# Leaving out TensorE's stand-in products at three layer norms of a two-layer streaming encoder

## The chip, the cores and the metric

The kernel runs as one program on the 8 NeuronCores of one Trainium2 chip. The metric is the device time in microseconds (us) of the slowest core. The cores do not talk to each other: each computes its own tokens from its own inputs, and the host puts the pieces together. Four cores (0, 2, 4, 6) carry the prompt, core 5 the sample; the other three run the same instructions on blank inputs.

## What is computed

Two layers, each a token mixer and a squared-ReLU MLP, and after each of these four sub-layers a layer norm of the scaled residual:

```python
def layer_norm(x, g, b):
    xf = x.astype(jnp.float32)
    mu = jnp.mean(xf, axis=-1, keepdims=True)
    var = jnp.mean(jnp.square(xf - mu), axis=-1, keepdims=True)
    return ((xf - mu) * lax.rsqrt(var + LN_EPS) * g + b).astype(x.dtype)

for i in range(DEPTH):                       # DEPTH = 2
    mix = ssd_mixer(x, ...) if i % 2 == 0 else chunk_mlp_mixer(x, ...)
    x = layer_norm(DN_ALPHA * x + mix, ln1_g[i], ln1_b[i])
    x = layer_norm(DN_ALPHA * x + sq_relu_ffn(x, ffn_w1[i], ffn_w2[i]), ln2_g[i], ln2_b[i])
```

The model width is 1024, the hidden width of the MLP 4096. Everything is float32.

## The kernel before, in words

**Work and staging.** A core owns 128 tokens (`OWN`) and, for the first layer's recurrent mixer, sees 384 earlier ones. The weights are one stream of 240 units of 128 x 1024 numbers (512 KB each). SyncE issues their loads into a ring of 20 buffers (`wraw`) and, from the second part on, 7 more (`wider`), each as soon as TensorE has finished the unit that held the buffer (`unit_done`). A float32 product is made of three products of rounded parts: ScalarE rounds a unit (`wh`, line 939), VectorE subtracts to get the rest (`wlow`, line 1160), and TensorE multiplies high by high, low by high and high by low (line 587, `tokens_unit`). So the three engines run down the same stream, ScalarE and VectorE a few units (`LEAD`) ahead of TensorE.

**A layer norm.** The order on each engine is written out by hand. The last units before a norm are done in column pieces (`last_units`, line 629), so that VectorE can begin on the first half of the row. VectorE (`layer_norm`, from line 1367) adds the residual (line 1379, and line 1393 for the last quarter), takes the statistics (lines 1384 and 1397), centres the row and multiplies by the gain (line 1410), and with the inverse deviation (ScalarE line 1077, VectorE line 1416) finishes the normed columns `xn` piece by piece (line 1424). The pieces are 1, 1, 2, 2 and 2 blocks of 128 columns (`CHUNKS`). TensorE turns each piece (`turn_normed`, line 816: a transpose of 128 x 128), ScalarE rounds it to `nh` (line 1085), VectorE makes the rest `nl`, and the next stage's products begin with the first turned piece (`normed_units`).

**What TensorE does while VectorE works on the row.** `norm_rows(n, warm)`, line 799, first spreads the gain and the shift of norm n over the partitions: four products of a 96-row selector with 512 columns (`row`, line 797), whose results VectorE reads. Then it issues `warm` more of the same products into a PSUM bank that nobody reads before it is written again:

```python
        for _ in range(warm):
            row(0 if n else 7, first)
```

These are the stand-ins. Norms 0 and 2 (those after the mixers) have `WARM_NORM` = 7 of them, called from `ffn` at line 832. Norm 1 has `WARM_NORM - 2` = 5, since two products that are needed (`spread_bias(0, ...)`, which spread a bias) follow there; they wait for VectorE's last residual addition. Norm 3 is the last; it has none. At the program's start there is another set of stand-ins, `WARM_START` = 14 products of 128 x 128 (`keep_warm`, line 651).

Of the kernel before, what the change touches and what calls it, by code (L numbers as in the profile page):

```python
# [53 lines left out]
SLOTS = 6  # L54
LEAD = 4
MID = 4
WARM_START, WARM_NORM = 14, 7


def held(n):  # L60
# [433 lines left out]
def tensor_program(pe, m, A):  # L494
# [300 lines left out]
    def row(bank, r, alone=True):  # L795

        return mm(m.ps[:, bank, :], m.sel[0:ROWS_K, r:r + 1].to_broadcast([ROWS_K, P]), m.rows[0:ROWS_K, :], start=True, stop=alone)  # L797

    def norm_rows(n, warm):

        first = R_NORM + 4 * n
        for h in range(2):
            last = row(2 + h, first + h)
        last.then_inc(S["norm_gain"], 1)
        for h in range(2):
            last = row((6 if n else 4) + h, first + 2 + h)
        last.then_inc(S["norm_shift"], 1)
        for _ in range(warm):
            row(0 if n else 7, first)
# [51 lines left out]
        for b in range(2):  # L861
            row(2 * h + b, first + b, alone=False)

    norm_rows(1, WARM_NORM - 2)
    pe.wait_ge(S["res_ready"], 3 * 2)
    spread_bias(0, R_BIAS + 4)
    for h in range(2):
# [660 lines left out]
def encoder_program(nc, A):  # L1528
    with ExitStack() as ctx:
        m = Memory(nc, ctx)  # L1530
        block = ctx.enter_context(nc.Block())

        @block.sync
        def _(eng):
            sync_program(eng, m, A)

        @block.gpsimd
        def _(eng):
            pool_program(eng, m, A)

        @block.scalar
        def _(eng):
            scalar_program(eng, m, A)

        @block.tensor
        def _(eng):
            tensor_program(eng, m, A)

        @block.vector
        def _(eng):  # L1550
            vector_program(eng, m, A)
# [116 lines left out]
```

## Time and profile before

| | |
|---|---|
| median of the runs | 534.16 us (3 runs, 532.99 to 563.37) |
| the profiled execution, its own time | 533.05 us |
| its span on the slowest core (core 4) | 531.3 us |
| spans of the eight cores | 529.7 to 531.3 us |
| mean granted TensorE clock of the cores | 0.996 to 0.999 |
| TensorE busy (PE) | 518.1 us, 98% of the span |
| VectorE (DVE), ScalarE (ACT), GpSimd (POOL) busy | 465.6, 370.7, 116.9 us |

The span is from the first to the last instruction of a core; the time of an execution is 1.75 us more than the longest span. PE is TensorE's products, PEld its loads of the stationary operand, which run beside the products. The end of a product is modelled: products issued one behind the other overlap in the rows, so a group of n of them is read by its length and its count. The granted clock is a share of the full 2.4 GHz; 0.50 is the lower level, 1.2 GHz.

### The profile page before, as it was taken

What the parts mean: (1) busy time and instruction counts of PE and PEld (TensorE: products, weight loads), DVE (VectorE), ACT (ScalarE), POOL (GpSimd) and SP (SyncE); (2) the same over time, 40 slices, a digit from 0 to 9 for tenths busy, and PEclk for the clock granted to TensorE, in tenths of its full rate; (3) what the DMA queues carried; (4) which work ended last, traced back from release to release, by engine and by line L of the source; (5) the groups of instructions that cost most, each with busy time, mean ns of one, the idle gap of its engine ahead of it and who ended that gap; (6) DMA issues with size and microseconds to landing.
All of it is one profiled execution on the core that took longest, in us unless ns stands there. A gap on an engine that the chain in (4) does not pass through costs nothing.

```text
span 531.3 us, 7517 instructions; the slowest of 8 cores (529.7 to 531.3 us)
## 1 busy us (share of the span) xinstructions
PE 518.1 (98%) x2615; PEld 435.6 (82%) x2615; DVE 465.6 (88%) x679; ACT 370.7 (70%) x501; POOL 116.9 (22%) x144
## 2 busy tenths in 40 slices
PE   8999999999999999999999999999999999999995
PEld 7788889898989898877788888888778888888884
DVE  4698969797979797999999897989999899989796
ACT  5595656565656565776599788839767839979780
POOL 1084643434343434223140000020100020000000
PEclk9999999999999999999999999999999999999998
DMA  8799934343434443499999999999999999999911
GB/s 246 201 315 334 349 138 133 126 134 124 136 122 124 136 140 119 127 299 334 342 312 333 347 331 312 348 338 309 343 334 311 332 342 336 323 336 341 318 60 39
DMA packets 38612, 133.18 MB, mean 251 GB/s; under 512 B 5248, under 2 KB 5760, under 8 KB 38512
## 3 DMA queue, kind: packets, MB, share of 16 engines
q1 hardware_dynamic: 37696, 130.04, 75.3%
q0 software_dynamic: 880, 2.67, 1.9%
q8 instruction: 21, 0.34, 0.3%
q14 instruction: 15, 0.12, 0.1%
HBM read 130.55 MB, written 2.15 MB: 250 GB/s over the span
## 4 chain that ended last, share of the span: by engine, by line
PE 79%; DVE 13%; DMA 3%; SPq 2%; issue 2%; POOL 1%; ACT 0%; DVEq 0%; ACTq 0%; POOLq 0%
PE ps L587 40%; PE ps L511 20%; DVE wlow L1160 7%; PE ps L569 3%; DMA mask<-mask 3%; PE ps L553 2%; PE ps L629 2%; PE ps L734 2%; DVE acc L1206 2%; PE ps L797 2%; PE ps L827 1%; PE ps L711 1%; PE ps L747 1%; POOL mv L428 1%; DVE wider_low L1160 1%
## 5 line engine op out<-in xcount | busy, mean ns | idle before, releaser
L1160 DVE TENSOR_TENSOR wlow<-wraw,wh 128x1024 fp32r<-128x1024 f32 x188 | 220.8, 1227 | 6.3 <-ACT wh L939 6.2
L939 ACT ACTIVATE wh<-wraw 128x1024 fp32r<-128x1024 f32 x190 | 191.6, 1064 | 16.5 <-PE ps L629 7.8
L511 PE MATMUL ps<-xs,wh 128*128 128x512 f32 x384 | 94.0, 394 | 0.0
L511 PEld LDWEIGHTS ps<-xs,wh 128*128 128x128 f32 x384 | 71.2, 188 | 15.2 <-DVE xs L1166 0.2
L1206 DVE SCALAR_TENSOR_TENSOR acc<-raw,conv_w,acc 128x512 f32<-128x512 f32 (+1 forms) x96 | 62.9, 656 | 3.0 <-ACT acc L969 0.4
L587 PE MATMUL ps<-wh,nh 128*128 128x512 f32 x192 | 60.3, 397 | 0.8 <-ACT nh L1085 0.8
L587 PE MATMUL ps<-wh,nl 128*128 128x512 f32 x192 | 59.0, 391 | 0.0
L1160 DVE TENSOR_TENSOR wider_low<-wider,wh 128x1024 fp32r<-128x1024 f32 x48 | 56.4, 1222 | 2.3 <-ACT wh L939 2.1
L587 PE MATMUL ps<-wh,kh 128*128 128x512 f32 x176 | 56.4, 393 | 0.0
L587 PE MATMUL ps<-wh,kl 128*128 128x512 f32 x176 | 55.7, 389 | 0.0
L939 ACT ACTIVATE wh<-wider 128x1024 fp32r<-128x1024 f32 x49 | 49.4, 1066 | 8.4 <-PE ps L587 5.0
L511 PE MATMUL ps<-xs,wlow 128*128 128x512 f32 x192 | 48.6, 389 | 0.0
L587 PE MATMUL ps<-wlow,kh 128*128 128x512 f32 x139 | 44.5, 393 | 2.0 <-DVE wlow L1160 2.0
L511 PEld LDWEIGHTS ps<-xs,wlow 128*128 128x128 f32 x192 | 36.0, 188 | 7.5
L587 PE MATMUL ps<-wlow,nh 128*128 128x512 f32 x136 | 42.1, 391 | 0.0
L587 PEld LDWEIGHTS ps<-wh,nl 128*128 128x128 f32 x192 | 35.8, 188 | 7.6
L587 PEld LDWEIGHTS ps<-wh,nh 128*128 128x128 f32 x192 | 34.9, 188 | 7.6 <-issue 1.2
L428 POOL TENSOR_SCALAR mv<-upto,da_h 128x128 fp32r<-128x128 f32 x32 | 27.5, 875 | 51.3 <-PE ps L722 36.6
L587 PEld LDWEIGHTS ps<-wh,kl 128*128 128x128 f32 x176 | 33.0, 188 | 7.0
L986 ACT ACTIVATE act<-acc 128x512 f32<-128x512 f32 x24 | 15.2, 631 | 32.9 <-DVE acc L1206 32.9
L587 PEld LDWEIGHTS ps<-wh,kh 128*128 128x128 f32 x176 | 32.6, 188 | 6.3
L587 PEld LDWEIGHTS ps<-wlow,kh 128*128 128x128 f32 x139 | 26.0, 188 | 9.5 <-DVE wlow L1160 4.2
(188 smaller groups left out, 759.0 us busy)
## 6 DMA issues: line engine op xcount, KB each, us to landing
wraw<-wstream SPq DMA_DIRECT2D x191, 512.0 KB, 17.9
wider<-wstream SPq DMA_DIRECT2D x49, 512.0 KB, 18.2
xr<-x SPq DMA_DIRECT2D x8, 256.0 KB, 6.7
h<-ssm_in POOLq DMA_DIRECT2D x8, 128.0 KB, 5.5
out_ssm_out<-hf POOLq DMA_DIRECT2D x8, 128.0 KB, 4.7
xtok<-x_tok SPq DMA_DIRECT2D x1, 512.0 KB, 7.6
wst<-w_spatial SPq DMA_DIRECT2D x1, 512.0 KB, 10.8
out_v_rows<-v POOLq DMA_DIRECT2D x1, 512.0 KB, 8.0
```

Of the source, the lines that this page charges most:

```text
L428: last = pool.tensor_scalar(m.mv[:, part, e], m.upto[:, :], da[:, h:h + 1], None, ALU.mult)
L511: return mm(m.ps[:, b, :], w[:, k * P:(k + 1) * P], x[:, k, :], start=first, stop=last)
L553: last = mm(m.ps[:, b, 0:2 * CT].rearrange("p (a t) -> p a t", a=2), w[:, at], m.xs[:, :, k, T - CT:T], start=(k, n) == (0, 0), stop=(k, n ...
L569: last = mm(m.ps[:, b, 0:GW], own(x, 4 * half + i), w[:, i * GW:(i + 1) * GW], start=(half, n, i) == (0, 0, 0), stop=(half, n, i) == (1, 2 ...
L587: last = mm(m.ps[:, bank + h, :], x, w[:, bank_cols(h)], start=k == 0 and part == "hh" and not add, stop=k == kn - 1 and part == "hl")
L629: return mm(out, x, w[:, at], start=first and k == kn - held(n) and part == "hh", stop=k == kn - 1 and part == "hl")
L734: mm(m.ps[:, 6, 0:GW], m.btok[:, c], m.xw[:, c], start=c == 0, stop=c == NCH - 2)
L797: return mm(m.ps[:, bank, :], m.sel[0:ROWS_K, r:r + 1].to_broadcast([ROWS_K, P]), m.rows[0:ROWS_K, :], start=True, stop=alone)
L939: f(m.high(u), m.landed(u), ACT.Copy).then_inc(S["w_hi"], 1)
L986: f(out, m.acc[:, u % 2, t0:T], ACT.Silu).then_inc(S["silu_done"], 1)
L1160: tt(m.low(u), m.landed(u), m.high(u), ALU.subtract).then_inc(S["w_lo"], 1)
L1206: stt(a, r[:, t0 + k:T + k], w[:, k:k + 1], a, ALU.mult, ALU.add).then_inc(S["conv_tap"], 1)
```

## The change

The number of stand-ins becomes 0 at norms 0 and 2, and also at norm 1, where the call is written out with 0. The start's 14 stay. No other instruction is added, removed or moved on any engine.

```diff
-WARM_START, WARM_NORM = 14, 7
+WARM_START, WARM_NORM = 14, 0
...
-    norm_rows(1, WARM_NORM - 2)
+    norm_rows(1, 0)
     pe.wait_ge(S["res_ready"], 3 * 2)
     spread_bias(0, R_BIAS + 4)
```

The order of TensorE's instructions around norm 0 (`ps` is PSUM, `kh`, `kl` the turned input of the stage before, `rows` and `sel` the spread rows' operands, `ident` and `xn` the operands of a transpose, `wh`, `nh` those of the next stage's first products):

```order
 L629 MATMUL ps<-wh,kl 128x256
 L629 MATMUL ps<-wlow,kh 128x256
-L797 MATMUL ps<-rows,sel 128x512 x11
+L797 MATMUL ps<-rows,sel 128x512 x4
 L816 MATMUL ps<-ident,xn 128x128 x2
 L587 MATMUL ps<-wh,nh 128x512 x2
```

Seven products of line 797 are gone between the last units and the first two transposes; at norm 2 the order changes in the same way. TensorE's order around norm 1, with the same names (`wider_low` is `wlow` in one of the 7 added buffers):

```order
 L629 MATMUL ps<-wh,kl 128x256
 L629 MATMUL ps<-wider_low,kh 128x256
-L797 MATMUL ps<-rows,sel 128x512 x11
+L797 MATMUL ps<-rows,sel 128x512 x6
 L816 MATMUL ps<-ident,xn 128x128 x2
 L587 MATMUL ps<-wh,nh 128x512 x2
```

Here five are gone, and six stay: the gain's and the shift's four and the bias's two.

## Rows read from the trace of the kernel before

**Rows 1.** The page, busy time of each engine (share of the span), instructions.

```profile
PE 518.1 (98%) x2615; PEld 435.6 (82%) x2615; DVE 465.6 (88%) x679; ACT 370.7 (70%) x501; POOL 116.9 (22%) x144
```

**Rows 2.** The page, chain that ended last, share of the span by engine.

```profile
PE 79%; DVE 13%; DMA 3%; SPq 2%; issue 2%; POOL 1%; ACT 0%; DVEq 0%; ACTq 0%; POOLq 0%
```

**Rows 3.** The chain in order of time at norm 0: start, us, what.

```profile
254.36 2.55 PE ps L797 x11
256.92 0.13 PE ps L816
```

**Rows 4.** Timeline, PE, norm 0: start, us, instructions, idle before and releaser.

```profile
254.20 2.72 PE L797 MATMUL ps<-rows,sel 96*128 96x512 f32 x11
256.75 0.48 PE L816 MATMUL ps<-ident,xn 128*128 128x128 f32 x2
257.49 0.70 PE L587 MATMUL ps<-wh,nh 128*128 128x512 f32 x2 [0.25 <-ACT nh L1085]
```

**Rows 5.** Timeline of all engines, the same stretch: VectorE's first normed columns, transposes' loads.

```profile
256.24 0.61 DVE L1424 SCALAR_TENSOR_TENSOR xn<-r,rstd,ps 128x128 f32<-128x128 f32 x2
256.64 0.40 PEld L816 LDWEIGHTS ps<-ident,xn 128*128 128x128 f32 x2 [0.16 <-DVE xn L1424]
```

**Rows 6.** Timeline, PE, norms 1 and 2; then line 816's idle by releaser.

```profile
349.34 2.72 PE L797 MATMUL ps<-rows,sel 96*128 96x512 f32 x11
351.89 0.48 PE L816 MATMUL ps<-ident,xn 128*128 128x128 f32 x2
...
429.27 2.72 PE L797 MATMUL ps<-rows,sel 96*128 96x512 f32 x11
431.83 0.48 PE L816 MATMUL ps<-ident,xn 128*128 128x128 f32 x2
...
  DVE xn L1424: 0.5, 3
```

**Rows 7.** Timeline, norm 3's four rows on PE, centring in norm 3 and norm 0.

```profile
524.41 1.09 PE L797 MATMUL ps<-rows,sel 96*128 96x512 f32 x4
...
527.38 0.74 DVE L1410 SCALAR_TENSOR_TENSOR r<-r,mv,ps 128x512 f32<-128x512 f32 x1
...
257.67 0.74 DVE L1410 SCALAR_TENSOR_TENSOR r<-r,mv,ps 128x512 f32<-128x512 f32 x1
```

**Rows 8.** PE idle at 224.86: timeline, then that stretch: us, busy, clock, DMA.

```profile
226.32 0.50 PE L587 MATMUL ps<-wlow,kh 128*128 128x512 f32 x1 [1.46 <-DVE wlow L1160]
...
224.86:226.32 1.46, 0.00 (x1) 1.00 1.11 370
```

**Rows 9.** Core 7's last products, clock in a later half microsecond; then core 6's.

```profile
523.99 1.09 PE L797 MATMUL ps<-rows,sel 96*128 96x512 f32 x4
...
527.00:527.50 0.50, 0.00 (x0) 0.53 0.00 0
...
522.64 1.09 PE L797 MATMUL ps<-rows,sel 96*128 96x512 f32 x4
...
528.50:529.00 0.50, 0.00 (x0) 0.00 (x0) 0.00 (x0) 0.00 (x0) 0.00 (x0) 0.68 0.29 94
```

**Rows 10.** The start's stand-ins on core 4, on core 5, and core 5's half microseconds.

```profile
2.57 6.34 PE L651 MATMUL ps<-upto,ones 128*128 128x128 f32 x28 [2.57 <-POOL after L373]
...
2.58 4.88 PE L651 MATMUL ps<-upto,ones 128*128 128x128 f32 x28 [2.58 <-POOL after L373]
...
5.00:5.50 0.50, 0.50 (x4) 1.00 0.36 147
5.50:6.00 0.50, 0.50 (x6) 1.00 0.96 324
```

**Rows 11.** Spans and granted clock of the cores: the slowest and the fastest.

```profile
core 4: 531.3 us, clock 0.997
core 1: 529.7 us, clock 0.996
```

**Rows 12.** ScalarE's waits: a weight unit's rounding waits for its load.

```profile
ACT wh L939 <- DMA wraw<-wstream: 1.4, 1, 1.4
```

## The prediction

> **What bounds the kernel now.** I read the busy times first: TensorE is busy in 518.1 of 531.3 us [rows 1], and the chain that ended last runs on it for 79% of the span [rows 2]. So an instruction less on TensorE is worth its time wherever nothing else holds the next one up. The chain in order of time even leads through the stand-ins, 2.55 us for the eleven products of line 797 at norm 0 [rows 3]. That must be looked at more closely, since a chain that goes back over an engine's own instructions takes them whether they do anything or not. The timeline shows what comes behind: eleven products from 254.20 to 256.92, two transposes from 256.75, the first product of the next stage at 257.49 after an idle 0.25 us for ScalarE's rounding [rows 4]. The load of the first transpose began at 256.64, and sat idle 0.16 us for VectorE's first normed columns [rows 5]. The same wait stands before the transposes of all three norms, 0.5 us in 3 times [rows 6]. So what ends last is VectorE's row, not the stand-ins. The number 7 only fills the time.
>
> **What is removed.** Eleven products take 2.72 us and four take 1.09 [rows 4, 7], so one takes (2.72 - 1.09) / 7 = 0.233 us. Seven at norm 0, seven at norm 2 and five at norm 1: 19 x 0.233 = 4.4 us of TensorE's busy time. It is not seven at each of the three, as norm 1 had five.
>
> **What that gives.** In time: nothing. The transposes need `xn`, which comes from VectorE at the same moment as before. From above, the gain is bounded by the overlap of the stand-ins' end with the transposes' beginning: 256.92 - 256.75 = 0.17 us, and the same at 352.06 against 351.89 and 431.99 against 431.83 [rows 4, 6], so at most 0.5 us in all. I take 0, since the load in front of them was waiting for VectorE. Does VectorE get faster when TensorE no longer writes PSUM beside it? Centring 512 columns took 0.74 us in norm 3, with TensorE done, and 0.74 in norm 0 with TensorE at work [rows 7]: 0.
>
> **What is added: a stretch in which TensorE stands still.** At norm 0 the four needed products end at 254.20 + 1.09 = 255.29, the transposes start at 256.75: 1.46 us idle. Then 0.48 us of transposes and about 0.26 us idle for ScalarE, until 257.49 [rows 4]. So over 2.20 us it works 0.48. Norm 2 has the same shape: 429.27 + 1.09 = 430.36 to 431.83, 1.47 us. At norm 1 six products stay: 349.34 + 1.09 + 2 x 0.233 = 350.90, to 351.89: 0.99 us [rows 6]. Nothing waits for the idle engine. What is at stake is its clock, which is granted at 2.4 GHz or at 1.2.
>
> What does the trace say of idle stretches of that size? It has one of equal length: 1.46 us at 224.86, waiting for VectorE, with the clock at 1.00 through it, and products without a gap behind it [rows 8]. It did not bring the clock down. And it has the end of the program. Core 7's last products end at 523.99 + 1.09 = 525.08; the half microsecond from 527.00 has a mean clock of 0.53, so 0.03 us of it were at 1.00 and the fall came at 527.03, after 1.95 us. Core 6's end at 522.64 + 1.09 = 523.73, and its clock fell only at 528.68 (a mean of 0.68 in the slice from 528.50, 0.18 us at 1.00), after 4.95 us [rows 9]. So between 1.95 and 4.95 us of idleness may be needed, and which of them is a matter of chance. The changed norms 0 and 2 lie between the two: longer than 1.46 if the second gap is added (1.72 us idle within 2.20), and just past 1.95 if the two transposes hardly count. I judge that the clock falls now and then: in about half of the cores at norm 0 and in about half at norm 2, and not at norm 1, where 0.99 us of idle is too little.
>
> The Trainium skill, TensorE: Matmul & The Clock Gate, section Why this matters for your kernels, asks only that idle gaps between bursts of products stay under about 3 us. By that rule nothing falls here and the time is that of the first rival. The trace disagrees in part, by core 7's 1.95 us. The same page, section Part 4: PE-mode transpose, says that transposes do not count as busy for the clock in the way products do; no run here shows that yet, and it would join the two gaps to one of 2.20 us, which speaks for a fall.
>
> **The price of one fall.** At the program's start TensorE issues its 14 stand-ins, two instructions each, without a gap, and the trace shows how long it stays slow by their pace, not by the clock column. On core 4 all 28 take 6.34 us; on core 5 they take 4.88, and the instructions that touch half a microsecond go from 4 in the slice from 5.00 to 6 in the next [rows 10]. So full speed came some 3.2 us after the first product at 2.58 on core 5, and on core 4 not within 6.34. While it is slow, half the work is done, so a fall costs between 3.2 / 2 = 1.6 and 6.34 / 2 = 3.2 us. Below nothing it can't be, as the removed products did no work. I take 1.6, core 5's end of it, because a fall that comes late finds TensorE already in a dense run of products. Nothing hides the loss: TensorE is the bound there, and the weights' loads follow its `unit_done`. Nor do they bound it later: over the whole program ScalarE's rounding waited for a load once, 1.4 us [rows 12].
>
> **The sum.** One fall on the slowest core: 531.3 + 1.6 = 532.9. A core in the middle of the spread (529.7 to 531.3 [rows 11], so 530.5) with both falls: 530.5 + 3.2 = 533.7. With eight cores, one or the other is nearly sure to happen, and the later counts: I take 533.5 as the span. An execution is 1.75 us over its span (533.05 - 531.3), which makes 535.2 us. The median of the runs shown, 534.16, lies 1.1 above the profiled execution, which is the scatter of such runs, and the sum would be 536.3 from there. A difference within 2%, or 10.7 us, is about what a measurement of this kernel can't tell from no change.
>
> **The rivals.**
> 1. *The clock holds.* The gap of 1.46 us at 224.86 speaks for it [rows 8], and core 6's 4.95 us [rows 9]. Against it speaks that the new gaps come as pairs, 0.48 us apart. Time: 533.05 us, or up to the median's 534.2.
> 2. *Faster, a little.* The stand-ins' tail did hold the transposes up. Price: 0.17 us at each of three norms, 533.05 - 0.5 = 532.5. Against it: the load's wait for VectorE [rows 5, 6].
> 3. *Slower by over 2%.* The clock falls at all three norms on one core and stays down, because the stretch after a norm, with its small waits for ScalarE and VectorE, isn't dense enough to bring it back. It decides from 2 x 10.7 = 21.4 us of low clock, or 7.1 us after each norm; at 9 us each the loss is 13.5 us: 533.05 + 13.5 = 546.6. Against it: core 4's start, where the low pace lasted a little over 6.34 us at the worst [rows 10], and that norm 1 has hardly a gap.
> 4. *The change does nothing at all* (the products were free in every sense) gives the same as 1 and can't be told from it by time, only by the clock column.
>
> **How the numbers follow.** The clock falls on some cores for a short while: 0.52, 535.2 us (its own range is 533.5 to 537.8: from one fall of less than 1.6 us that a faster core takes, up to two falls at the dearer price on the fastest core, 529.7 + 6.3 + 1.75). It holds: 0.37, 533.05. A little faster: 0.07, 532.5. Much slower: 0.04, 546.6. The range from 532.3 to 537.7 takes in these but for the edges of the first and the whole of the last. Within 2% are the first three, 0.96, of which I leave 0.01 for a gain that no row shows: faster 0.01, same 0.95, slower 0.04.
>
> **What the profile after would show.** TensorE busy some 4 us less, line 797 with 32 products in place of 51, and at norms 0 and 2 an idle stretch near 1.5 us before the transposes, with VectorE as releaser. The first transposes start at the same distance behind the last quarter's addition (line 1393) as before; if sooner, rival 2 holds. The clock column, by core, in slices behind 257, 352 and 432 shows 0.50 for some 3 us on some cores and 1.00 on others, and products of 512 columns follow one another there at up to twice the 0.233 us. If it is 1.00 everywhere, the forecast's step on the clock is wrong. If it is low for 6 us and more, its price is too small. A time over 538 would mean that the low clock lasts, or that it falls in places where I see no gap.

## The result and the profile after

The changed kernel takes 536.11 us in the median of 20 runs, the kernel before 533.57 us in 20 beside them. The ratio is 1.0047, with a 95% interval from 1.0033 to 1.0062: slower by half a per cent, within the 2%. In some executions, of the kernel before too, some cores ran at a lower clock over a long stretch; such executions are left out of the ratio, the four cores of that die out of the counts below, and in the one profile that has such cores, 4 and 5 of norm 2 alone, the other six are read.

The profiled execution took 536.57 us. Its page, busy time by engine and the chain that ended last:

```profile
PE 516.7 (97%) x2596; PEld 432.9 (81%) x2596; DVE 465.4 (87%) x679; ACT 371.4 (69%) x501; POOL 115.0 (21%) x144
PE 77%; DVE 15%; DMA 3%; issue 2%; SPq 2%; POOL 1%; ACT 0%; DVEq 0%; ACTq 0%; POOLq 0%
```

TensorE has 19 products fewer and is busy 1.4 us less [rows 1], not 4.4 less. This is the slowest core, 5. On cores 0 and 3, whose clock did not fall, TensorE is busy 514.0 and 513.5 us, against 517.6 and 517.7 before: 3.6 and 4.2 us less. The span by core, with the mean granted clock:

```profile
core 0: 530.3 us, clock 0.999
...
core 4: 532.2 us, clock 0.995
core 5: 534.8 us, clock 0.996
core 6: 530.9 us, clock 0.995
core 7: 530.9 us, clock 0.995
```

Four cores of eight, 4 to 7, have lost clock in their middle, each of them once, at norm 0. Such a short drop to the lower clock is called a fall below. TensorE's timeline on core 5, at norm 0, which answers to [rows 4]:

```profile
256.36 1.09 PE L797 MATMUL ps<-rows,sel 96*128 96x512 f32 x4
258.82 0.59 PE L816 MATMUL ps<-ident,xn 128*128 128x128 f32 x2 [1.36 <-DVE xn L1424]
259.61 0.70 PE L587 MATMUL ps<-wh,nh 128*128 128x512 f32 x2 [0.20 <-ACT nh L1085]
260.14 0.65 PE L587 MATMUL ps<-wlow,nh 128*128 128x512 f32 x2
260.61 0.62 PE L816 MATMUL ps<-ident,xn 128*128 128x128 f32 x2
260.87 1.20 PE L587 MATMUL ps<-wh,nh 128*128 128x512 f32 x2
```

And the same place on core 0:

```profile
255.72 0.59 PE L816 MATMUL ps<-ident,xn 128*128 128x128 f32 x2 [1.35 <-DVE xn L1424]
256.51 0.70 PE L587 MATMUL ps<-wh,nh 128*128 128x512 f32 x2 [0.20 <-ACT nh L1085]
257.04 0.62 PE L587 MATMUL ps<-wlow,nh 128*128 128x512 f32 x2
257.50 0.38 PE L816 MATMUL ps<-ident,xn 128*128 128x128 f32 x2
257.64 0.70 PE L587 MATMUL ps<-wh,nh 128*128 128x512 f32 x2
```

Both cores stand still for 1.36 and 0.20 us. On core 0 the third pair of products takes 0.70 us as the first did; on core 5 it takes 1.20. The slices of core 5 (us, busy, clock, DMA) show between which times:

```profile
260.50:261.00 0.50, 0.50 (x5) 0.60 0.90 369
261.00:263.50 2.50, 2.50 (x9) 0.50 1.02 375
263.50:264.00 0.50, 0.50 (x2) 0.50 1.11 369
264.00:264.50 0.50, 0.50 (x4) 0.99 0.94 344
```

The clock fell at 260.6 (0.60 in the first slice is 0.1 us at 1.00) and rose at 264.0: 3.4 us at 1.2 GHz, with TensorE busy throughout. What that costs is read from the last quarter's addition to the first result of the next stage. On core 5 and then on core 0:

```profile
256.59 0.40 DVE L1393 TENSOR_TENSOR r<-r,ps 128x256 f32<-128x256 f32 x1
273.68 1.06 ACT L1110 ACTIVATE hq<-ps 128x512 f32<-128x512 f32 x2
...
253.50 0.40 DVE L1393 TENSOR_TENSOR r<-r,ps 128x256 f32<-128x256 f32 x1
269.00 1.06 ACT L1110 ACTIVATE hq<-ps 128x512 f32<-128x512 f32 x2
```

17.09 us with a fall and 15.50 without one. The same two lines on core 4 of the kernel before:

```profile
254.42 0.40 DVE L1393 TENSOR_TENSOR r<-r,ps 128x256 f32<-128x256 f32 x1
269.99 1.07 ACT L1110 ACTIVATE hq<-ps 128x512 f32<-128x512 f32 x2
```

That is 15.57 us. So a fall costs 1.6 us, and a norm without one is 0.07 us shorter than it was. Core 5's lead over the others, 2.6 us, has another part: its addition at norm 0 already came at 256.6 and core 4's at 254.0, before anything that the change touches.

### The profile page after: what moved, and what is told of

It reads as the page before. It is cut to its first block, busy times and chain, and to the rows that moved or that the text cites. A ratio compares the mean times of both kernels' runs of the same rounds, so it can differ in the third digit from the quotient of the medians.

```text
span 534.8 us, 7479 instructions; the slowest of 8 cores (530.3 to 534.8 us)
## 1 busy us (share of the span) xinstructions
PE 516.7 (97%) x2596; PEld 432.9 (81%) x2596; DVE 465.4 (87%) x679; ACT 371.4 (69%) x501; POOL 115.0 (21%) x144
## 4 chain that ended last, share of the span: by engine, by line
PE 77%; DVE 15%; DMA 3%; issue 2%; SPq 2%; POOL 1%; ACT 0%; DVEq 0%; ACTq 0%; POOLq 0%
PE ps L587 40%; PE ps L511 19%; DVE wlow L1160 7%; PE ps L569 3%; DMA mask<-mask 3%; PE ps L553 2%; PE ps L734 2%; PE ps L629 2%; DVE acc L1206 2%; PE ps L827 1%; PE ps L711 1%; PE ps L747 1%; POOL mv L428 1%; DVE wider_low L1160 1%; SPq L321 1%
## 6 DMA issues: line engine op xcount, KB each, us to landing
xr<-x SPq DMA_DIRECT2D x8, 256.0 KB, 7.4
```

## Experiments

The kernels are named here by what they do. The numbers in brackets are the stand-ins at norms 0, 1 and 2; the kernel before is (7, 5, 7), the changed one (0, 0, 0). The changed kernel was also run again as it is. All the others are made by writing the three numbers out. The transposes and the second gap change one place more, which is shown there. The edit for norm 0 alone:

```diff
-WARM_START, WARM_NORM = 14, 7
+WARM_START, WARM_NORM = 14, (0, 5, 7)
...
-        norm_rows(n, WARM_NORM)
+        norm_rows(n, WARM_NORM[n])
...
-    norm_rows(1, WARM_NORM - 2)
+    norm_rows(1, WARM_NORM[1])
```

The slowest core's time scatters by about 1 us, so I counted over cores. Every execution gives eight spans and mean clocks. In 172 cores of the kernel before, beside the first group of runs, none had a mean clock of 0.995 or lower (called a low core below); in 236 and 196 beside the second and third there were 7 and 5. One fall of 3.4 us at half clock takes 3.4 x 0.5 / 531 = 0.0032 off the mean. In the profiles 13 of the 20 cores with a fall stand at 0.995 or lower, and none of those without one. The count misses some since the mean also holds the low clock at the program's end [rows 9], which differs from core to core. "Falls a core" is the mean clock lost against the kernel before of the same group, divided by 0.0032.

Each group ran on a chip of its own, beside the kernel before: the first four lines of the table; the second gap, (4, 2, 4), (2, 0, 2) and (6, 4, 6); the same again and the last two. A dash means too few executions for a ratio.

| kernel | cores | clock 0.995 or lower | falls a core | ratio to before, interval |
|---|---|---|---|---|
| norm 0 alone (0, 5, 7) | 64 | 16 | 0.13 | 1.0018 [0.9997, 1.0039] |
| norm 1 alone (7, 0, 7) | 76 | 7 | 0.17 | 1.0011 [0.9989, 1.0034] |
| norm 2 alone (7, 5, 0) | 36 | 14 | 0.47 | - |
| transposes for products | 28 | 2 | 0.04 | - |
| the same again | 80 | 4 | 0.03 | 0.9991 [0.9965, 1.0016] |
| changed, second gap filled | 80 | 17 | 0.14 | 1.0019 [0.9995, 1.0044] |
| (4, 2, 4) | 80 | 5 | 0.00 | 0.9986 [0.9968, 1.0005] |
| (2, 0, 2) | 80 | 13 | 0.15 | 0.9999 [0.9976, 1.0023] |
| (6, 4, 6) | 80 | 4 | -0.01 | 0.9995 [0.9967, 1.0022] |
| changed kernel again | 80 | 51 | 1.05 | 1.0032 [1.0006, 1.0057] |
| (14, 10, 14) | 68 | 4 | 0.13 | 1.0093 [1.0062, 1.0123] |

The standard error of the falls a core is 0.04 to 0.12. The last line shows how far it can be trusted: 0.13, though none of its 24 profiled norms has a fall.

Not every fall is at a norm. In the profile of (4, 2, 4) cores 0 and 6 have one near 38 and 35 us, on core 0 behind 1.88 us in which TensorE waited for a rounded weight unit (us, busy, clock, DMA):

```profile
36.40:38.28 1.88, 0.00 (x1) 1.00 1.00 366
38.28:41.90 3.62, 3.62 (x9) 0.53 1.02 333
```

Their spans are 535.3 and 534.5 us, and the other six are 529.6 to 531.8. The 12 low cores of the kernel before look like these: none has a span under 533.2 us. So a low core with a shorter span points at a norm. Of the low cores that is so for 15 of 16 with norm 0 alone, 5 of 7 with norm 1 alone, 13 of 14 with norm 2 alone, 9 of 17 with the second gap filled and 4 of 13 of (2, 0, 2), and for none with (4, 2, 4), (6, 4, 6) or transposes. The changed kernel's cores, often with two falls, and the longer ones of (14, 10, 14) can't be read in this way.

**Norm 0 alone.**

> Only norm 0 loses its seven stand-ins; norm 1 keeps 5, norm 2 keeps 7. The numbers computed are the same. Theory A (TensorE's clock falls after the two gaps of a changed norm and stays down for one stretch of 3.4 us, at 1.5 us each): each core either has no fall or one near 256 to 261 us, never at 350 or 431; a core with the fall is 1.5 us later behind it than ahead of it; over the executions the slowest core is 0.5 to 1.6 us above the kernel before, 534.1 to 535.2 us. Theory B (the clock has nothing to do with it; the changed program only begins later on some core, by chance): no step behind norm 0 on any core, time as before within 0.3 us.

In the profile core 1 has a fall and the other seven none (us, busy, clock, DMA of core 1):

```profile
255.00:258.00 3.00, 1.53 (x6) 1.00 1.00 365
258.00:261.50 3.50, 3.50 (x12) 0.52 1.01 350
261.50:265.00 3.50, 3.50 (x18) 0.99 0.93 327
```

Its stretch from line 1393 to line 1110 takes 17.10 us; the others' take 15.50 to 15.53. Nothing of the sort stands at norms 1 and 2 on any core. Theory A holds, theory B falls: the step is behind the norm, on the core that has the fall. The expected 0.5 to 1.6 us on the slowest core can't be told from nothing by the ratio (1.0018, with an interval from 0.9997).

**Norm 1 alone.**

> Only norm 1 loses its five stand-ins. Theory A as the prediction had it (0.99 us of idle is too little): no core's clock falls near 352 us, mean clocks as before (0.996 to 0.999), time within 0.3 us of the kernel before, and each core 0.05 to 0.1 us earlier behind norm 1. Theory A2 (some executions of the changed kernel have mean clocks as low as 0.984, which is more than two falls, so norm 1 has falls as well): mean clocks down to 0.993 on some cores, a step of 1.5 us at norm 1, time up by 0.3 to 1.5 us.

No core of the profiled execution has a fall, and the gap ahead of the transposes is 0.89 us there, not 0.99. But 7 of 76 cores stand at 0.995 or lower, 5 of them with short spans, where the kernel before had none in 172. That speaks for A2. What shows a fall at norm 1 is the profile of (2, 0, 2), below.

**Norm 2 alone.**

> Only norm 2 loses its seven stand-ins. Theory A: as norm 0 alone, with the fall near 432 to 437 us on some cores, time 534.1 to 535.2 us, mean clocks down to 0.993 and not below. If norm 2 shows no falls in any execution, its gap of 1.47 us is not what norm 0's is, and something else at norm 0 (the wait ahead of its last units) takes part.

Four of the six cores read (0, 3, 6 and 7) have a fall at norm 2 (core 7: us, busy, clock, DMA):

```profile
430.00:433.00 3.00, 1.45 (x6) 1.00 1.02 341
433.00:436.50 3.50, 3.50 (x13) 0.52 1.00 337
436.50:440.00 3.50, 3.50 (x18) 0.99 1.01 343
```

Their stretches to the end of the next stage take 17.10 to 17.12 us, the other two's 15.51 and 15.53. No mean clock was below 0.993 on the cores counted. The three norms alone add up to 0.13 + 0.17 + 0.47 = 0.77 falls a core, the changed kernel had 1.05 beside its own runs of the kernel before. The errors of the four counts together are 0.18, and the chips are two, so this neither shows nor excludes that the norms act on one another.

**Stand-ins as transposes.** The edit, with (7, 5, 7):

```diff
-        for _ in range(warm):
-            row(0 if n else 7, first)
+        for _ in range(2 * warm):
+            pe.transpose(m.ps[:, 0 if n else 7, 0:P], m.ident[:, :], m.ident[:, :])
```

> The stand-ins stay, but as transposes: 14, 10 and 14 transposes of the 128 x 128 identity in place of 7, 5 and 7 products of 512 columns, so TensorE's time is filled nearly as before (0.109 us each, 1.5 us at norms 0 and 2). If transposes don't count as work for the clock (the Trainium skill, TensorE: Matmul and The Clock Gate, Part 4): falls as in the changed kernel or more, time 535.5 to 537 us, cores' mean clocks down to 0.99. If any work of TensorE keeps it up: no falls, clocks 0.996 to 0.999, time as before within 0.3 us.

With 28 cores the count was thin, so it was run once more:

> Stand-ins of transposes once more (14, 10 and 14), since few undisturbed cores were to be had before. If transposes keep the clock up as products do: 0 to 0.1 falls a core, none in the profile's 24 norms. If they don't: 0.9 a core as in the changed kernel, some 15 falls in 24 norms at the most and at least 4.

Over both, 6 of 108 cores stand at 0.995 or lower, and no core has a fall at any of the 48 norms of the two profiles. On the second run's chip it was 4 of 80, against 51 of 80 of the changed kernel and 5 of 196 of the kernel before. On core 0 of the second:

```profile
254.26 1.69 PE L809 MATMUL ps<-ident 128*128 128x128 f32 x14
255.79 0.57 PE L816 MATMUL ps<-ident,xn 128*128 128x128 f32 x2
...
254.00:266.00 12.00, 11.80 (x61) 1.00 0.99 337
```

Transposes keep the clock up as products do. The Trainium skill (TensorE: Matmul & The Clock Gate, section Part 4: PE-mode transpose) says of transposes that they do not count as busy in the same way. For these transposes of float32 it is not so: with them out of the count the clock would have had as little to go by as in the changed kernel, which fell in 51 cores of 80.

**The second gap filled.** The changed kernel (0, 0, 0), and in `normed_units`:

```diff
         turn_normed(n, 1)
+        if n != 1:
+            row(0, R_NORM)
+            row(0, R_NORM)
         part(0, "hh hl")
```

> No stand-ins ahead of the transposes at any norm, as in the changed kernel, but at norms 0 and 2 two products of 512 columns (nobody reads them) stand between the first two transposes and the first product, where TensorE stood still for ScalarE's rounding. The first gap of 1.36 to 1.47 us stays. If the two gaps must add up for a fall (the prediction's reading): no or hardly any falls at norms 0 and 2, under 0.15 a core in each, and the rest is norm 1's 0.2 a core. If the first gap alone is enough: falls as in the changed kernel, 0.9 a core in all. The two products may hold the first product up by up to 0.1 us at each of the two norms.

Core 0's timeline at norm 0 (the three lines added shift the lines behind them by 3):

```profile
254.19 1.09 PE L800 MATMUL ps<-rows,sel 96*128 96x512 f32 x4
256.64 0.59 PE L819 MATMUL ps<-ident,xn 128*128 128x128 f32 x2 [1.36 <-DVE xn L1427]
256.98 0.71 PE L800 MATMUL ps<-rows,sel 96*128 96x512 f32 x2
257.53 0.63 PE L587 MATMUL ps<-wh,nh 128*128 128x512 f32 x2
```

The gap of 1.36 us is as it was, the one behind the transposes is gone. The first product starts 0.1 us later behind the transposes, as was allowed for. Of 80 cores 17 stand at 0.995 or lower, against 51 of the changed kernel. The profile still has one fall at norm 0 and one at norm 2, in 16 such norms, where the changed kernel's two profiles have 11 in 32. So the first gap and the transposes behind it are enough by themselves, and with the second gap falls seem to come more often.

That the two gaps add up is not shown by this. The changed kernel was not run on this chip, and the rate is not the same everywhere: up to norm 0 the kernel with norm 0 alone changed runs the very instructions of the changed one, yet 1 of its 8 profiled cores fell there, against 8 of 16. What speaks for it on every chip is the idle stretch at 225 us [rows 8], with products without a gap behind it: it is 1.46 to 1.52 us long on all 104 cores of the 13 profiles, and the clock fell behind it on none.

**Four and two stand-ins.**

> Four stand-ins at norms 0 and 2 and two at norm 1 in place of 7, 5 and 7; the gap ahead of the transposes is then some 0.6 us at each norm. Theory A (the fall needs a long idle stretch): no falls, mean clocks 0.996 to 0.999 as before, and the time of the kernel before or up to 0.2 us less. If any idle time at all feeds falls in proportion: 0.88 x 0.4 = 0.35 a core.

> Two stand-ins at norms 0 and 2, none at norm 1, so the gap ahead of the transposes is some 1.0 us at each of the three. Norm 1 alone, with that gap, had 0.17 falls a core. Theory A: about 0.1 to 0.2 a core at each norm, 0.3 to 0.6 in all, none below a mean clock of 0.990, and the slowest core 0.3 to 1.5 us over the kernel before.

With four left the count is near that of the kernel before, 5 of 80 against 7 of 236, none of the five with a short span, and no norm in the profile has a fall. The gap ahead of the transposes is 0.42 to 0.45 us there, not 0.6. The 0.35 falls a core that the other theory, falls in proportion to idle time, expected are out. But they were taken from the changed kernel on another chip. From this chip's 0.15 with two left, where the gap is 0.88 to 0.90 us, proportion would make 0.07, and the count can't exclude that. With two left 13 of 80 stand low, and core 0 has its fall at norm 1, behind gaps that norm 1 has in the changed kernel too (timeline; then us, busy, clock, DMA):

```profile
350.67 0.59 PE L816 MATMUL ps<-ident,xn 128*128 128x128 f32 x2 [0.89 <-DVE xn L1424]
351.46 1.08 PE L587 MATMUL ps<-wh,nh 128*128 128x512 f32 x2 [0.20 <-ACT nh L1085]
...
348.00:351.50 3.50, 2.41 (x13) 1.00 1.01 350
351.50:355.00 3.50, 3.50 (x10) 0.51 1.00 297
355.00:358.00 3.00, 3.00 (x17) 1.00 0.99 348
```

The expected 0.3 to 1.5 us on the slowest core were not to be seen (0.9999, with 0.24% on either side).

**One stand-in less.**

> Six stand-ins at norms 0 and 2 and four at norm 1: the same fill, but its tail ends 0.23 us sooner. If the stand-ins' tail held the first transposes up (cores without a fall in the changed kernel gained 0.05 to 0.1 us at each norm), each core is some 0.05 us earlier behind each norm than ahead of it, 0.15 us in all, with no falls. If not, no step. The time of the slowest core can't tell it: 533.4 to 533.8 us.

Core 4 at norm 0, TensorE and then VectorE's first columns and the transposes' load:

```profile
255.13 0.58 PE L816 MATMUL ps<-ident,xn 128*128 128x128 f32 x2
255.91 0.70 PE L587 MATMUL ps<-wh,nh 128*128 128x512 f32 x2 [0.20 <-ACT nh L1085]
...
254.72 0.61 DVE L1424 SCALAR_TENSOR_TENSOR xn<-r,rstd,ps 128x128 f32<-128x128 f32 x2
255.12 0.40 PEld L816 LDWEIGHTS ps<-ident,xn 128*128 128x128 f32 x2 [0.40 <-DVE xn L1424]
```

From the start of the first columns to the load it is 0.40 us, and was 0.40 before [rows 5]. From the load to the transpose it is 0.01, and was 0.11 [rows 4, 5]. So the transposes start 0.10 us sooner. From line 1393 to line 1110 it takes 15.51 us, where the kernel before had 15.57. All 24 norms of the profile show it, by about 0.05 us each: 0.16 us in all, far inside the interval of the ratio.

**The changed kernel again, and twice the stand-ins.**

> The changed kernel once more, beside the two that follow on one chip. Falls: 0.9 a core over the kernel before, mean clocks down to 0.987 to 0.990 on some cores; a core's stretch from the last quarter's residual addition to the end of the next stage takes 1.5 to 1.6 us more where it has a fall, and 0.05 us less where it has none. Time 535.3 to 536.8 us against 533.5 to 535.5 of the kernel before.

Seven falls in the 24 norms of the profile, four at norm 0 and three at norm 2. The slowest core, 3, has two of them (us, busy, clock, DMA; then its span):

```profile
258.00:262.50 4.50, 4.12 (x12) 0.62 1.02 373
...
436.00:440.00 4.00, 4.00 (x15) 0.57 1.01 335
...
core 3: 535.6 us, clock 0.990
```

Its stretches take 16.99 and 17.13 us. Over all cores counted the mean span is 532.91 us against 531.40 of the kernel before beside it, 1.51 more. Falls at their price less the small gains make 1.05 x 1.58 - 3 x 0.06 = 1.48 us. That closes the sum, within the 0.17 us that the error of the falls a core makes.

> Twice the stand-ins, 14, 10 and 14. What lies beyond the cover costs its whole length: seven more products at 0.233 us are 1.63 us, of which nothing is hidden, as the first seven filled the wait to within 0.1 us; five more are 1.16 us. Sum 2 x 1.63 + 1.16 = 4.4 us: 537.9 us, ratio 1.008, on every core alike, no falls. If the wait still had room (rival): less than 3 us.

```profile
253.94 4.34 PE L797 MATMUL ps<-rows,sel 96*128 96x512 f32 x18
258.11 0.38 PE L816 MATMUL ps<-ident,xn 128*128 128x128 f32 x2
```

On core 0 the stretch to the end of the next stage takes 17.19 us at norm 0, 1.62 more than 15.57. On all eight cores it is 1.6 more at norms 0 and 2 and 1.15 at norm 1, 4.4 in all; the mean span is 535.93 us, 4.5 over 531.40. The stand-ins' cover was full, and every product beyond it costs its whole 0.233 us.

## Why the prediction came out as it did

The forecast was 535.2 us with a range of 532.3 to 537.7; 536.11 was measured. Its mechanism is the one that the runs show. Its steps:

- *19 products, 4.4 us of busy time, worth nothing.* The count and the size are right (32 products of line 797 remain; doubling them cost 4.4 us). Of the busy time 3.6 and 4.2 us are gone on cores 0 and 3, and only 1.4 on the slowest, where the lower clock stretches what is left.
- *The gain from the transposes, taken as 0.* This step failed, by little. The bound of 0.17 us a norm was right, but the reason for taking 0 was not: the load of the transpose waited for VectorE, and the transpose itself then waited 0.11 us more for the stream of the last stand-in. The load's wait alone does not show what ends last. Rival 2's mechanism is real: 0.10 us sooner at the transposes, 0.06 at the end of the stage, 0.2 us in three norms.
- *The idle stretches.* 1.47 us was expected at norms 0 and 2, 1.35 to 1.36 was shown at norm 0 on cores 0, 4 and 5, with the 0.1 us by which the transposes moved up; at norm 1 it is 0.89 in place of 0.99. The second gap is 0.20 us, not 0.26.
- *Where the clock falls.* "About half of the cores at norm 0 and about half at norm 2, and not at norm 1" was too even. In the profiles of three kernels with norm 0 changed (the changed one twice, norm 0 alone) there are 9 falls in 24 cores. Norm 2 has 0 and 3 in the changed kernel's two profiles and 4 of 6 cores in its own. That norm 1 has none, as 0.99 us is too little, is wrong: (2, 0, 2) has a fall there, and 7 of 76 cores stand low with norm 1 alone changed. In all a core had 1.05 falls, as many as were forecast.
- *That the two gaps add up.* Probable, and not shown: with the second filled 17 of 80 cores stood low, without 51 of 80, but on two chips. The thought behind it, that the two transposes between the gaps hardly count, has the stand-ins made of transposes against it.
- *The price.* 1.6 us a fall was taken, 3.2 us at half speed; measured were 3.4 us in every fall, and 1.6 us, with 1.48 (16.99 less 15.51) as the least. The dearer bound of 3.2 us did not come.
- *The sum.* That the slowest core is one with two falls is borne out: a core's mean clock was 0.990 or lower, which takes two, in 13 of 16 executions beside the first kernel before and in 10 of 10 when run again, and the slowest core was such a one in 12 and in 9. No counted core of the kernel before was so low. 2.2 us on the slowest core were forecast, and 2.5 us (0.47% of 533.57) measured, 1.7 in the second comparison (0.32% of 535.4). The 0.9 us between 535.2 and 536.11 lies in part in the base, as the profiled execution of the kernel before was 0.5 us under its median of 20. In the profiled execution itself the agreement has luck in it: its slowest core had one fall, and its 2.6 us over core 4, which had one fall as well, came from before norm 0.
- *The first rival,* that the clock holds, is out. The Trainium skill (TensorE: Matmul & The Clock Gate, section Why this matters for your kernels) asks for idle gaps under about 3 us. Every gap at these norms meets that; still the clock fell behind 1.36 us, a transposing pair and 0.20 us more. *The third rival,* a low clock that lasts, was not seen: it was up again after 3.4 us at every fall.

What stays open is why one core falls and another, with the same instructions and gaps alike to 0.02 us, does not, and why norm 0 alone had fewer falls (0.13 a core) than norm 2 alone (0.47), and than norm 0 of the changed kernel (8 in 16 profiled cores). The first was measured on 64 cores and the second on 36; cores of one execution may not be independent, so it may be chance.

## What to carry to other kernels

Products that nobody reads are not waste if they stand in a wait that can't be shortened: they cost nothing up to the wait's end, and their full length beyond it (0.233 us each here). Enough is less than full: with four of seven no fall was left at a norm, and one less than full frees the 0.1 us by which the last one delays what follows. To judge a fall of the clock, don't look at the slowest core's time but count over all cores of many executions, and read the step in the one core that has it.

## What was not expected of the hardware

- An idle stretch of 0.89 us with one of 0.20 behind it (norm 1 of (2, 0, 2)) brought the clock down, though only once in the 56 norms of the profiles that have these gaps. One of 1.46 to 1.52 us at 225 us never did, on 104 cores.
- Transposes of 128 x 128 float32 kept the clock up: no fall in 48 norms, where the empty gaps had 11 in 48 in the two profiles of the changed kernel.
- The clock was low for 3.4 us in every fall looked at, whether it began 2.8 us behind line 1393's addition (core 3 of the changed kernel run again, 258.8 against 256.0) or 4.0 (core 5 above).
